# Normalizing the prompt's sliding-window probabilities on ScalarE in place of VectorE (Hymba decoder step, 8 cores)

## The chip, the cores and the metric

The kernel runs on the 8 cores of one Trainium2 chip. Each core runs the same program on its own 256 prompt tokens and its own 4 decode tokens. No core waits for another. The metric is the device time of the slowest core in microseconds. Of the engines, TensorE (PE) multiplies and transposes into PSUM, VectorE (DVE), ScalarE (ACT) and GpSimd (POOL) work element by element, and SyncE (SP) issues the transfers. Each engine runs its instructions in program order and is held to the others by semaphores.

## The reference

One decoder layer. The input projection feeds two groups of heads: an mLSTM with matrix memory, and sliding-window attention with 8 query heads and 2 key heads, window 128, a sink per head and a relative bias. Their outputs are joined, projected, normalized, and go through a SwiGLU feed-forward. The part that matters here is the softmax of the prompt's window attention:

```python
def sink_softmax(s, valid, sinks):
    snk = sinks.astype(jnp.float32).reshape(SWA_KV_HEADS, SWA_GROUP, 1, 1)
    s = jnp.where(valid, s, NEG_INF)
    mx = jnp.maximum(jnp.max(s, -1, keepdims=True), snk)
    p = jnp.exp(s - mx)
    return p / (jnp.sum(p, -1, keepdims=True) + jnp.exp(snk - mx))

def swa_prompt(q, k, v, sinks, rel_bias):
    ...
    s = jnp.einsum('bnqhgd,bnkhd->bnhgqk', qb, kk) * (SWA_HD ** -0.5) + rel_pos_bias(dist, rel_bias)
    p = sink_softmax(s, valid[None, :, None, None], sinks)
    o = jnp.einsum('bnhgqk,bnkhd->bnqhgd', p, vv).reshape(B, S, SWA_WIDTH).astype(q.dtype)
    ...
```

## The kernel before

Products in full precision are made of three reduced-precision matmuls (high by high, high by low, low by high; lines 663 to 665). ScalarE rounds each weight slab to its high part (`whi`, line 990, called through `round_behind`), GpSimd (line 514) and later VectorE (line 1512) subtract to get the low part. Four slabs are in flight. The order of the work on each engine is written out by hand.

The kernel goes through the prefix tokens for keys and values first (to about 160 us), then through projections of its own tokens (steps MK, SK, SV, SQ, MV, MQ, MO, eight products each), the heads, the output projection (WO), the feed-forward (F1, F2) and the last normalization.

The window attention of the prompt lies between the projections MV and MO. It has four stages: 2 blocks of 128 queries times 2 halves of four heads. Each stage goes through this chain:

- `window_scores` (PE, L774): scores of four heads, into banks 2 and 3.
- `window_max` (DVE, L1362 to L1368): adds the bias into `pw` (two buffers, by stage), takes the maximum, writes its negative `nmx` and the sink's exponent `snk`.
- `window_exp` (ACT, L1040, L1043): four exponentials of 128x256 in place, each with its sum to `psums`, then that of the sinks.
- `window_norm` (DVE, L1374 to L1376): sum, reciprocal and one multiplication 128x1024 of `pw` with the shares `snk`.
- `window_turn` (PE, L785): eight transposes of `pw` into banks 6 and 7, after `win_normed`.
- `window_copy`: ScalarE copies bank 6 to `ptw` (L990), then VectorE bank 7 (L1381), which waits for ScalarE's half.
- `window_values` (PE, L796) into bank 5, and `window_mix` (ACT, L990), which copies it to `mix`.

Between these lie the decode tokens' attention and the mLSTM's small products. They share one PSUM bank, called SLOT, in a fixed order: each use by PE (`through`) waits until the use before it has been taken out (`slot_taken`). The order around the change is: new_kv, decode_scores, decode_probs (L720), decode_values, v_tokens 0 and 1 (L740, taken out by ScalarE to `vtok`), scores 0 (L728, taken out by VectorE in `weigh_scores`), v_tokens 2, scores 1 to 3. TensorE runs scores 0 in the middle of projection MQ + 1.

On ScalarE, `from_slot` takes v_tokens 1 right behind `window_copy(1)`. On VectorE, `window_norm(0)` stands ahead of `window_max(1)`, and behind that come the three operations that normalize the decode probabilities (L1657 to L1659), for which L720 waits.

Of the kernel before, what the change touches and what calls it, by code (L numbers as in the profile page):

```python
# [17 lines left out]
ALU = mybir.AluOpType  # L18
ACT = mybir.ActivationFunctionType
AX = mybir.AxisListType  # L20

P = 128
# [30 lines left out]
SPAN = 2 * W  # L53
# [55 lines left out]
def slot(name, i=0):  # L109

    return SLOT_ORDER.index((name, i)) + 1
# [28 lines left out]
def bass_hymba_step(nc, io):  # L140
# [3 lines left out]
    def sem(name):  # L144
        return nc.alloc_semaphore(name)

    with ExitStack() as ctx:
# [43 lines left out]
        mx, nmx, snk, psums = (a.sb(n, [P, 2 * 8]) for n in "mx nmx snk psums".split())  # L191
# [26 lines left out]
        for n, width in (("k", KVW), ("v", VGW)):  # L218
# [41 lines left out]
        pw = e.sb("pw", [P, 2, 4, SPAN])  # L260
# [8 lines left out]
        pair = e.sb("pair", [P, 2, 2, T])  # L269
# [47 lines left out]
        heads_full, heads_sq, ssq_full, sq_sum, head_root, late_gates, head_mixed = (  # L317
            sem(n) for n in "heads_full heads_sq ssq_full sq_sum head_root late_gates head_mixed".split())
        kw_own, upd_full, upd_done = sem("kw_own"), sem("upd_full"), sem("upd_done")
        (win_full, win_max, win_snk, win_exp, win_normed, win_turned, win_copied, win_out, win_mixed, sv_turned, sv_tokens) = (  # L320
            sem(n) for n in "win_full win_max win_snk win_exp win_normed win_turned win_copied win_out win_mixed sv_turned sv_tokens".split())
        qb_ready, sw_max, sw_snk, sw_exp, sw_normed = (sem(n) for n in "qb_ready sw_max sw_snk sw_exp sw_normed".split())
        mix_hi, mix_split = sem("mix_hi"), sem("mix_split")
        silu_done, h_done, h_hi, h_split = sem("silu_done"), sem("h_done"), sem("h_hi"), sem("h_split")
# [60 lines left out]
        stages = [(c, hh) for c in range(OB) for hh in range(2)]  # L385
        stores = []

        with nc.Block() as block:
# [599 lines left out]
            def _(act):  # L988
                own = Ordered(act, act_own)
# [12 lines left out]
                def round_slab(s):  # L1002
                    if s >= STREAMED:
                        return
                    _, _, lo, hi = STREAM[s]
                    act.wait_ge(raw_in[s % RAW_SLOTS], 16 * (s // RAW_SLOTS + 2))
                    if s >= HI_SLOTS:
                        act.wait_ge(slab_done, STREAM[s - HI_SLOTS][1] + 1)
                    copy(whi[:, s % HI_SLOTS, 0:hi - lo], raw[:, s % RAW_SLOTS, 0:hi - lo]).then_inc(hi_done, 1)

                def round_behind(step):

                    round_slab(PLACE[step] + HI_SLOTS)
# [10 lines left out]
                def from_slot(dst, name, i=0, src=lambda b: b[:, 0:T]):  # L1024
                    act.wait_ge(slot_full, slot(name, i))
                    copy(dst, src(bank[SLOT])).then_inc(slot_taken, 1)

                def decays(h):

                    act.wait_ge(exponents_ready, 1)  # L1030
                    nc.scalar.activation(dcy[:, h, 0:2 * P], dcy[:, h, 0:2 * P], ACT.Exp, bias=ucol[:, 0, h:h + 1])
                    nc.scalar.activation(dcy[:, h, 2 * P:SMP], dcy[:, h, 2 * P:SMP], ACT.Exp, bias=ucol[:, 1, h:h + 1])
                    nc.scalar.activation(dcy[0:DT, h, SMP:SMP + DT], dcy[0:DT, h, SMP:SMP + DT], ACT.Exp, bias=ucol[0:DT, 2, h:h + 1]).then_inc(a_exp, 1)

                def window_exp(i):
                    c, pair = stages[i]
                    act.wait_ge(win_max, i + 1)
                    for n in range(4):
                        at = c * 8 + 4 * pair + n
                        nc.scalar.activation(pw[:, i % 2, n], pw[:, i % 2, n], ACT.Exp, bias=nmx[:, at:at + 1], accum_out=psums[:, at:at + 1])  # L1040
                    act.wait_ge(win_snk, i + 1)
                    at = slice(c * 8 + 4 * pair, c * 8 + 4 * pair + 4)
                    nc.scalar.activation(snk[:, at], snk[:, at], ACT.Exp).then_inc(win_exp, 1)  # L1043

                def window_copy(i):
                    act.wait_ge(win_turned, i + 1)
                    if i:
                        act.wait_ge(win_out, i)
                    copy(ptw[:, 0], bank[6][:]).then_inc(win_copied, 1)

                def window_mix(i):
                    c, pair = stages[i]
                    act.wait_ge(win_out, i + 1)
                    copy(mix[:, 4 + 2 * pair:6 + 2 * pair, c * P:c * P + P], bank[5][:, 0:SPAN].rearrange("p (r q) -> p r q", r=2)).then_inc(win_mixed, 1)
# [133 lines left out]
                own(nc.scalar.activation(sw[:], sw[:], ACT.Exp, bias=snmx[:, 0:1], accum_out=ssum[:, 0:1]))  # L1188
                act.wait_ge(sw_snk, 1)
                nc.scalar.activation(ssnk[:], ssnk[:], ACT.Exp).then_inc(sw_exp, 1)  # L1190
                for h in range(2, H):
                    round_behind(SQ + h)
                decays(2)
                window_exp(1)
                window_copy(0)
                decays(3)
                window_mix(0)
                window_exp(2)
# [1 line left out]
                from_slot(vtok[:, 0, :, 0:P], "v_tokens", 0, tokens)  # L1200
                round_behind(MQ)
                window_copy(1)
                from_slot(vtok[:, 1, :, 0:P], "v_tokens", 1, tokens)
                round_behind(MQ + 1)
                window_mix(1)
# [1 line left out]
                window_exp(3)  # L1207
                round_behind(MQ + 2)
                window_copy(2)
                round_behind(MQ + 3)  # L1210
                window_mix(2)
                window_copy(3)
# [32 lines left out]
                for step in range(WO, F1):  # L1245
# [7 lines left out]
                    if step - WO - 4 in range(3):  # L1253
                        i = step - WO - 4
# [30 lines left out]
            def _(dve):  # L1285
                own = Ordered(dve, dve_own)
# [18 lines left out]
                def take(step):  # L1305
                    slab_full(dve, step)
                    if step in (SK, SV):
                        ins = nc.vector.tensor_copy(skv[:, step - SK], acc(step))
                    elif SQ <= step < MV:
                        ins = nc.vector.tensor_scalar(projq[:, step - SQ], acc(step), SWA_SCALE, None, ALU.mult)  # L1310
                    else:
                        at = step - MK if step < SK else H + step - MV
                        ins = nc.vector.tensor_copy(proj[:, at], acc(step))
                    ins.then_inc(proj_taken, 1)
# [38 lines left out]
                def window_max(i):  # L1353
                    c, pair = stages[i]
                    dve.wait_ge(win_full, i + 1)
                    if i >= 2:
                        dve.wait_ge(win_turned, i - 1)
                    for r in range(2):
                        for gr in range(2):
                            n = 2 * r + gr  # L1360
                            at, hd = 4 * pair + n, gr * J + 2 * pair + r
                            ins = nc.vector.tensor_tensor_reduce(pw[:, i % 2, n], bank[2 + gr][:, r * SPAN:r * SPAN + SPAN], bias[:, c, hd],  # L1362
                                                                 1.0, sinks[:, at:at + 1], ALU.add, ALU.max, mx[:, c * 8 + at:c * 8 + at + 1])
                    own(ins)
                    s = slice(c * 8 + 4 * pair, c * 8 + 4 * pair + 4)
                    nc.vector.tensor_scalar(nmx[:, s], mx[:, s], -1.0, None, ALU.mult).then_inc(win_max, 1)
                    dve.wait_ge(win_max, i + 1)
                    nc.vector.tensor_tensor(snk[:, s], sinks[:, 4 * pair:4 * pair + 4], nmx[:, s], ALU.add).then_inc(win_snk, 1)  # L1368

                def window_norm(i):  # L1370
                    c, pair = stages[i]
                    s = slice(c * 8 + 4 * pair, c * 8 + 4 * pair + 4)
                    dve.wait_ge(win_exp, i + 1)
                    own(nc.vector.tensor_tensor(snk[:, s], snk[:, s], psums[:, s], ALU.add))  # L1374
                    own(nc.vector.reciprocal(snk[:, s], snk[:, s]))
                    nc.vector.tensor_tensor(pw[:, i % 2], pw[:, i % 2], snk[:, s].unsqueeze(2).broadcast_to([P, 4, SPAN]), ALU.mult).then_inc(win_normed, 1)  # L1376

                def window_copy(i):
                    dve.wait_ge(win_turned, i + 1)
                    dve.wait_ge(win_copied, 2 * i + 1)  # L1380
                    nc.vector.tensor_copy(ptw[:, 1], bank[7][:]).then_inc(win_copied, 1)  # L1381
# [182 lines left out]
                for i in range(2):  # L1564
                    last = nc.vector.tensor_copy(vs[:, NCH - 1, 2 * i:2 * i + 2, 0:P], bank[4 + i][:, 0:HALF].rearrange("p (h e) -> p h e", e=P))
# [85 lines left out]
                dve.wait_ge(sw_max, 1)  # L1651
                nc.vector.tensor_tensor(ssnk[:], sinkcol[:], snmx[:], ALU.add).then_inc(sw_snk, 1)
                take(MV + 1)
                window_norm(0)
                window_max(1)
                dve.wait_ge(sw_exp, 1)
                own(nc.vector.tensor_tensor(ssnk[:], ssnk[:], ssum[:], ALU.add))  # L1657
# [4 lines left out]
                dve.wait_ge(slot_full, slot("decode_probs"))  # L1662
                nc.vector.tensor_copy(pt1[:], bank[SLOT][:, 0:32])
                nc.vector.tensor_copy(pt2[:], bank[SLOT][0:DT, 32:64]).then_inc(slot_taken, 1)
                window_norm(1)
                take(MV + 3)
                window_max(2)
                dve.wait_ge(slot_full, slot("decode_values"))
# [4 lines left out]
                ins.then_inc(slot_taken, 1)  # L1673
                take(MQ)
                window_copy(1)
                window_norm(2)
                weigh_scores(0)
                take(MQ + 1)
                window_max(3)
# [2 lines left out]
                dve.wait_ge(states_in, 16)  # L1682
                sum_weights(0)
                window_copy(2)
                window_norm(3)
                weigh_scores(2)
                take(MQ + 3)
                sum_weights(1)
# [186 lines left out]
```

## Time and profile before

| | us |
|---|---|
| median of 3 runs | 542.29 (541.35 to 544.93) |
| the profiled execution | 542.34 |
| span of its slowest core | 540.6 |
| spans of its cores | 534.0 to 540.6 |
| PE busy | 515.1 (95%) |
| DVE busy | 299.8 (55%) |
| ACT busy | 203.5 (38%) |
| POOL busy | 177.5 (33%) |

Times in the trace are microseconds from the start of the span of core 0, the slowest. A row of a timeline is a run of instructions: its start, its duration, engine, line, operation, what it writes and reads, and in brackets how long the engine stood idle before it and who ended that. A duration holds the latency of the engine, so instructions in a row overlap a little. The granted clock is given as a share of TensorE's full 2.4 GHz.

### The profile page before, as it was taken

What the parts mean: (1) busy time and instruction counts of PE and PEld (TensorE: products, weight loads), DVE (VectorE), ACT (ScalarE), POOL (GpSimd) and SP (SyncE); (2) the same over time, 40 slices, a digit from 0 to 9 for tenths busy, and PEclk for the clock granted to TensorE, in tenths of its full rate; (3) what the DMA queues carried; (4) which work ended last, traced back from release to release, by engine and by line L of the source; (5) the groups of instructions that cost most, each with busy time, mean ns of one, the idle gap of its engine ahead of it and who ended that gap; (6) DMA issues with size and microseconds to landing.
All of it is one profiled execution on the core that took longest, in us unless ns stands there. A gap on an engine that the chain in (4) does not pass through costs nothing.

```text
span 540.6 us, 9317 instructions; the slowest of 8 cores (534.0 to 540.6 us)
## 1 busy us (share of the span) xinstructions
PE 515.1 (95%) x3798; PEld 484.2 (90%) x3798; DVE 299.8 (55%) x579; ACT 203.5 (38%) x336; POOL 177.5 (33%) x203
## 2 busy tenths in 40 slices
PE   9899999899999999999999998999999999999990
PEld 8798898888998899978888888999999999999980
DVE  3622210241212572476758697689897997556644
ACT  3602120221102322065456455345565645544422
POOL 0200000000000744045653483264655654443323
PEclk9999999999999999999999998999999999999996
DMA  7870235602310042335231553467756556566613
GB/s 217 279 193 9 79 40 79 146 11 80 118 40 1 0 143 95 88 125 162 79 113 55 163 158 104 118 176 199 202 180 192 172 182 186 157 175 181 184 55 79
DMA packets 26338, 67.79 MB, mean 125 GB/s; under 512 B 4156, under 2 KB 9240, under 8 KB 26168
## 3 DMA queue, kind: packets, MB, share of 16 engines
q1 hardware_dynamic: 26296, 67.20, 43.6%
q8 instruction: 30, 0.49, 0.4%
q14 instruction: 12, 0.10, 0.1%
HBM read 63.88 MB, written 3.44 MB: 125 GB/s over the span
## 4 chain that ended last, share of the span: by engine, by line
PE 81%; DVE 9%; DMA 3%; ACT 3%; issue 1%; SPq 1%; POOL 0%; ACTq 0%; DVEq 0%
PE psum L663 15%; PE psum L664 15%; PE psum L665 15%; PE psum L644 5%; PE psum L646 5%; PE psum L645 5%; PE psum L628 4%; PE psum L630 4%; PE psum L629 4%; PE psum L700 2%; DMA wkraw<-in_wK 2%; DVE dsq L1397 1%; DVE pw L1362 1%; DMA raw<-in_wO 1%; PE psum L796 1%
## 5 line engine op out<-in xcount | busy, mean ns | idle before, releaser
L514 POOL TENSOR_TENSOR wlo<-raw,whi 128x256 fp32r<-128x256 f32 x149 | 144.2, 985 | 319.9 <-ACT whi L990 319.8
L990 ACT ACTIVATE whi<-raw 128x1024 fp32r<-128x1024 f32 (+1 forms) x90 | 93.3, 1041 | 109.7 <-DMA raw<-in_wF 45.2
L663 PE MATMUL psum<-xgh,whi 128*128 128x262 f32 x352 | 101.1, 287 | 2.0 <-DVE xgl L1487 2.0
L664 PE MATMUL psum<-xgl,whi 128*128 128x262 f32 x352 | 100.6, 286 | 0.0
L665 PE MATMUL psum<-xgh,wlo 128*128 128x262 f32 x352 | 100.4, 285 | 0.0
L1512 DVE TENSOR_TENSOR wlo<-raw,whi 128x768 fp32r<-128x768 f32 (+1 forms) x73 | 76.2, 1046 | 40.4 <-ACT whi L990 40.1
L663 PEld LDWEIGHTS psum<-xgh,whi 128*128 128x128 f32 x352 | 67.2, 191 | 2.5 <-DVE xgl L1487 2.2
L664 PEld LDWEIGHTS psum<-xgl,whi 128*128 128x128 f32 x352 | 67.3, 191 | 0.0
L665 PEld LDWEIGHTS psum<-xgh,wlo 128*128 128x128 f32 x352 | 67.1, 191 | 0.0
L646 PE MATMUL psum<-wvh,xl 128*128 128x256 f32 x224 | 63.4, 283 | 0.0
L644 PE MATMUL psum<-wvh,xh 128*128 128x256 f32 x224 | 63.3, 283 | 0.0
L645 PE MATMUL psum<-wvl,xh 128*128 128x256 f32 x224 | 63.1, 282 | 0.0
L663 PE MATMUL psum<-hh,whi 128*128 128x260 f32 x176 | 50.1, 285 | 0.5 <-POOL wlo L514 0.5
L665 PE MATMUL psum<-hh,wlo 128*128 128x260 f32 x176 | 49.9, 283 | 0.0
L664 PE MATMUL psum<-hl,whi 128*128 128x260 f32 x176 | 49.7, 283 | 0.0
L628 PE MATMUL psum<-wkh,xh 128*128 128x512 f32 x112 | 44.7, 399 | 3.0 <-DVE wkl L1531 1.5
L630 PE MATMUL psum<-wkh,xl 128*128 128x512 f32 x112 | 44.3, 396 | 0.0
L629 PE MATMUL psum<-wkl,xh 128*128 128x512 f32 x112 | 44.3, 396 | 0.0
L1291 DVE TENSOR_TENSOR xl<-xraw,xh 128x512 fp32r<-128x512 f32 x28 | 17.8, 687 | 46.3 <-ACT xh L990 46.3
L1298 DVE COPY vs<-psum 128x256 f32<-128x256 f32 x26 | 9.8, 419 | 60.7 <-PE psum L646 60.7
L644 PEld LDWEIGHTS psum<-wvh,xh 128*128 128x128 f32 x224 | 42.3, 189 | 0.9 <-issue 0.6
L645 PEld LDWEIGHTS psum<-wvl,xh 128*128 128x128 f32 x224 | 42.2, 188 | 0.2
(326 smaller groups left out, 1066.7 us busy)
## 6 DMA issues: line engine op xcount, KB each, us to landing
raw<-in_wF SPq DMA_DIRECT2D x44, 512.0 KB, 4.5
raw<-in_w SPq DMA_DIRECT2D x16, 512.0 KB, 3.6
xraw<-in_xp SPq DMA_DIRECT2D x28, 256.0 KB, 4.9
raw<-in_wA SPq DMA_DIRECT2D x14, 512.0 KB, 3.9
raw<-in_wO SPq DMA_DIRECT2D x8, 512.0 KB, 3.6
raw<-in_w SPq DMA_DIRECT2D x8, 384.0 KB, 3.2
wvraw<-in_wV SPq DMA_DIRECT2D x4, 520.0 KB, 13.5
wkraw<-in_wK SPq DMA_DIRECT2D x4, 512.0 KB, 9.0
```

The lines of the kernel that those rows point to most:

```text
L514: ins = nc.gpsimd.tensor_tensor(wlo[:, s % RAW_SLOTS, part], raw[:, s % RAW_SLOTS, part], whi[:, s % HI_SLOTS, part].bitcast(F32), ALU.sub ...
L628: pe.matmul(out[:], x[:, k, tok], kvh[0][:, k], start=(k == 0), stop=False)
L629: pe.matmul(out[:], x[:, k, tok], kvl[0][:, k], start=False, stop=False)
L630: last = pe.matmul(out[:], r[:, k, tok], kvh[0][:, k], start=False, stop=(k == KD - 1))
L644: pe.matmul(out, x[:, k, tok], kvh[1][:, k, cols], start=(k == 0), stop=False)
L645: pe.matmul(out, x[:, k, tok], kvl[1][:, k, cols], start=False, stop=False)
L646: last = pe.matmul(out, r[:, k, tok], kvh[1][:, k, cols], start=False, stop=(k == KD - 1))
L663: pe.matmul(out, a_hi, xhi[:, k], start=first, stop=False)
L664: pe.matmul(out, a_hi, xlo[:, k], start=False, stop=False)
L665: return pe.matmul(out, a_lo, xhi[:, k], start=False, stop=final)
L990: copy = lambda dst, src, scale=1.0: nc.scalar.activation(dst, src, ACT.Copy, scale=scale)
L1512: nc.vector.tensor_tensor(wlo[:, s % RAW_SLOTS, part], raw[:, s % RAW_SLOTS, part], whi[:, s % HI_SLOTS, part].bitcast(F32), ALU.subtract) ...
```

## The change

The multiplication of the exponentials with the shares moves from VectorE to ScalarE. VectorE's `window_shares` keeps the sum and the reciprocal and signals a new semaphore, `win_shares`. ScalarE's new `window_norm` waits for it and scales each of the four heads by its own operation, a Copy with a factor per partition, in place; the last one signals `win_normed`. In ScalarE's program the four calls are put behind the decode exponentials (stage 0) and behind `window_copy(i - 1)` (stages 1 to 3). VectorE's calls stay where they were.

```diff
+                def window_norm(i):
+
+                    c, pair = stages[i]
+                    act.wait_ge(win_shares, i + 1)
+                    for n in range(4):
+                        at = c * 8 + 4 * pair + n
+                        last = nc.scalar.activation(pw[:, i % 2, n], pw[:, i % 2, n], ACT.Copy, scale=snk[:, at:at + 1])
+                    last.then_inc(win_normed, 1)
+
...
                 nc.scalar.activation(ssnk[:], ssnk[:], ACT.Exp).then_inc(sw_exp, 1)
+                window_norm(0)
                 for h in range(2, H):
                     round_behind(SQ + h)
                 decays(2)
                 window_exp(1)
                 window_copy(0)
+                window_norm(1)
                 decays(3)
                 window_mix(0)
                 window_exp(2)
...
                 round_behind(MQ)
                 window_copy(1)
+                window_norm(2)
                 from_slot(vtok[:, 1, :, 0:P], "v_tokens", 1, tokens)
...
                 window_copy(2)
+                window_norm(3)
                 round_behind(MQ + 3)
...
-                def window_norm(i):
+                def window_shares(i):
                     c, pair = stages[i]
                     s = slice(c * 8 + 4 * pair, c * 8 + 4 * pair + 4)
                     dve.wait_ge(win_exp, i + 1)
                     own(nc.vector.tensor_tensor(snk[:, s], snk[:, s], psums[:, s], ALU.add))
-                    own(nc.vector.reciprocal(snk[:, s], snk[:, s]))
-                    nc.vector.tensor_tensor(pw[:, i % 2], pw[:, i % 2], snk[:, s].unsqueeze(2).broadcast_to([P, 4, SPAN]), ALU.mult).then_inc(win_normed, 1)
+                    nc.vector.reciprocal(snk[:, s], snk[:, s]).then_inc(win_shares, 1)
...
-                window_norm(0)
+                window_shares(0)
...
```

The other three calls on VectorE are renamed in the same way.

## Rows read from the trace of the kernel before

**Rows 1.** The page: span, and the chain that ended last by engine.

```profile
span 540.6 us, 9317 instructions; the slowest of 8 cores (534.0 to 540.6 us)
...
PE 81%; DVE 9%; DMA 3%; ACT 3%; issue 1%; SPq 1%; POOL 0%; ACTq 0%; DVEq 0%
```

**Rows 2.** Waits of PE: who waited for whom, us in total, times, longest.

```profile
PE psum L663 <- DVE xgl L1487: 2.0, 1, 2.0
...
PE psum L720 <- DVE sw L1659: 1.1, 1, 1.1
PE psum L663 <- ACT gate L1064: 1.0, 1, 1.0
```

**Rows 3.** Timeline of PE, 231 to 250 us: start, duration, instruction, idle before.

```profile
231.01 1.14 PE L774 MATMUL psum<-skv,projq 64*128 64x256 f32 x8
...
235.04 1.03 PE L785 MATMUL psum<-ident,pw 128*128 128x128 f32 x8
237.22 0.22 PE L720 MATMUL psum<-ident,sw 32*128 32x32 f32 x1 [1.14 <-DVE sw L1659]
...
240.48 1.08 PE L796 MATMUL psum<-ptw,svtok 128*64 128x256 f32 x8
...
247.08 1.03 PE L785 MATMUL psum<-ident,pw 128*128 128x128 f32 x8
...
249.83 0.59 PE L728 MATMUL psum<-proj 128*128 128x256 f32 x2
```

**Rows 4.** Timeline of DVE, 232 to 239 us.

```profile
232.07 0.18 DVE L1375 RECIPROCAL snk<-snk 128x4 f32<-128x4 f32 x1
232.28 1.22 DVE L1376 TENSOR_TENSOR pw<-pw,snk 128x1024 f32<-128x1024 f32 x1
...
236.61 0.46 DVE L1659 TENSOR_SCALAR sw<-sw,ssnk 32x132 f32<-32x132 f32 x1
...
238.44 0.69 DVE L1381 COPY ptw<-psum 128x512 f32<-128x512 f32 x1 [1.03 <-ACT ptw L990]
```

**Rows 5.** Groups of ACT by form: shapes, count, busy us, mean ns, idle before.

```profile
L1122 ACT ACTIVATE x<-x,gb 128x260 f32<-128x260 f32 x8 | 4.7, 591 | 0.0
...
L1095 ACT ACTIVATE xgh<-x,gb 128x260 fp32r<-128x260 f32 x8 | 3.9, 509 | 6.3 <-DVE x L1417 6.3
...
L990 ACT ACTIVATE mixh<-mix 128x260 fp32r<-128x260 f32 x8 | 3.0, 412 | 5.8 <-DVE mix L1407 5.8
```

**Rows 6.** Timeline of ACT, 232 to 245 us.

```profile
232.37 2.03 ACT L990 ACTIVATE whi<-raw 128x1024 fp32r<-128x1024 f32 x2
...
235.69 0.51 ACT L1040 ACTIVATE pw<-pw,nmx 128x256 f32<-128x256 f32 x1 [0.42 <-DVE nmx L1366]
...
237.76 0.58 ACT L990 ACTIVATE ptw<-psum 128x512 f32<-128x512 f32 x1
...
244.64 0.51 ACT L1040 ACTIVATE pw<-pw,nmx 128x256 f32<-128x256 f32 x1 [2.65 <-DVE nmx L1366]
```

**Rows 7.** Timeline of ACT, 248 to 265 us.

```profile
248.31 0.58 ACT L990 ACTIVATE ptw<-psum 128x512 f32<-128x512 f32 x1
248.78 0.59 ACT L990 ACTIVATE vtok<-psum 128x512 f32<-128x512 f32 x1
...
263.66 1.06 ACT L990 ACTIVATE whi<-raw 128x1024 fp32r<-128x1024 f32 x1 [3.18 <-PE psum L665]
```

**Rows 8.** Timeline of DVE, 248 to 251 us.

```profile
248.98 0.69 DVE L1381 COPY ptw<-psum 128x512 f32<-128x512 f32 x1 [1.28 <-ACT ptw L990]
...
249.97 0.18 DVE L1375 RECIPROCAL snk<-snk 128x4 f32<-128x4 f32 x1
```

**Rows 9.** PE by stretch, core 0, then core 6: busy (matmuls), clock, DMA share, GB/s.

```profile
326.00:332.00 6.00, 5.95 (x32) 0.72 0.26 90
...
326.00:332.00 6.00, 6.00 (x45) 1.00 0.51 170
```

**Rows 10.** Waits of PE on core 5, 215 to 300 us.

```profile
PE psum L720 <- DVE sw L1659: 1.9, 1, 1.9
```

More of the change, by code:

```diff
@@ L319, in bass_hymba_step @@
         kw_own, upd_full, upd_done = sem("kw_own"), sem("upd_full"), sem("upd_done")
-        (win_full, win_max, win_snk, win_exp, win_normed, win_turned, win_copied, win_out, win_mixed, sv_turned, sv_tokens) = (
-            sem(n) for n in "win_full win_max win_snk win_exp win_normed win_turned win_copied win_out win_mixed sv_turned sv_tokens".split())
+        (win_full, win_max, win_snk, win_exp, win_shares, win_normed, win_turned, win_copied, win_out, win_mixed, sv_turned, sv_tokens) = (
+            sem(n) for n in "win_full win_max win_snk win_exp win_shares win_normed win_turned win_copied win_out win_mixed sv_turned sv_tokens".split())
         qb_ready, sw_max, sw_snk, sw_exp, sw_normed = (sem(n) for n in "qb_ready sw_max sw_snk sw_exp sw_normed".split())
@@ L1664, in _ @@
                 nc.vector.tensor_copy(pt2[:], bank[SLOT][0:DT, 32:64]).then_inc(slot_taken, 1)
-                window_norm(1)
+                window_shares(1)
                 take(MV + 3)
@@ L1675, in _ @@
                 window_copy(1)
-                window_norm(2)
+                window_shares(2)
                 weigh_scores(0)
@@ L1684, in _ @@
                 window_copy(2)
-                window_norm(3)
+                window_shares(3)
                 weigh_scores(2)
```

## The prediction

> **What bounds the kernel now.** I read the page first, then TensorE's waits, then the timelines of TensorE, ScalarE and VectorE around the changed stage, last the granted clock by stretch.
>
> The page gives a span of 540.6 us, and the chain that ended last belongs to TensorE for 81% [rows 1]. So a change on VectorE or ScalarE costs or gains only what it does to TensorE's stops. There are few: the table of waits names 1.1 us at L720 in the changed stage, and later 1.0 us on the gates and 2.0 us on the first split of the feed-forward input [rows 2].
>
> The stop at L720 (turning the decode probabilities) is the one that VectorE's multiplication causes. TensorE finished turning window 0 (eight transposes from 235.04, 1.03 us) and started L720 only at 237.22 [rows 3]. L720 waits for L1659, which VectorE ran at 236.61, behind the window maximum of stage 1, and that stood behind the multiplication L1376 (232.28, 1.22 us) [rows 4]. Everywhere else in this stage TensorE is fed in time: its values of window 0 start at 240.48 and its scores of head 0 (L728) at 249.83, with no idle time shown [rows 3].
>
> **What goes away on VectorE.** Four multiplications of 128x1024; the first took 1.22 us [rows 4]. Only the first has anybody late behind it. Without it, the maximum of stage 1 can begin when the shares are done (reciprocal 232.07 + 0.18 = 232.25) and the scores are there (231.01 + 1.14 = 232.15) [rows 3, 4], so some 1.2 us sooner. L1659 then ends near 235.87 in place of 237.07, before TensorE ends the turn at 236.07. The stop at L720 vanishes: TensorE is 1.1 us ahead there.
>
> **What is added on ScalarE.** Sixteen operations 128x256 with a factor per partition. No Copy with such a factor is in the trace. Nearest is the gain of xgh, Identity with a factor per partition, 128x260: 0.509 us. A Copy of that size with a constant took 0.412, an Identity with factor and bias per partition 0.591 [rows 5]. Operations in a row overlap: two roundings took 2.03 us where a single one takes 1.06, so 0.09 [rows 6, 7]. The next operation thus starts 0.42, 0.32 or 0.50 us behind. For 256 elements I take 0.40, so 1.6 us for four; the bounds are 1.3 and 2.0. No table load comes with it: the Copy to ptw at 237.76 already runs between Exps [rows 6].
>
> The Trainium skill, page "ScalarE: Activation LUTs", section "What ACT_TABLE_LOAD costs", charges each operand that is a pointer per partition 93 ns over an immediate. The rows agree for Identity (0.509 against 0.412), and no row shows it for Copy. By that rule the sum stays at my value; without the charge it would be the lower bound.
>
> **Stage 0.** ScalarE is free at 232.37, the shares are ready at 232.25 [rows 4, 6]. The four end near 234.06, still before TensorE wants to turn at 235.04 [rows 3]: no new stop there. What queues behind on ScalarE: two roundings of weights (for MQ+1 and MQ+2, first used more than 10 us later), decays, the exponentials of stage 1, then the copy of window 0 to ptw. The exponentials had 0.42 us idle ahead of them [rows 6], and their maximum now comes sooner, so the chain is late by 1.6 - 0.42 = 1.18 us: copy at 238.94 in place of 237.76. VectorE copies its half only after it: 238.44 + 1.18 = 239.62, ending 0.69 later at 240.31 [rows 4, 6]. TensorE, 1.1 us ahead, would want it near 239.3 and now stands about 1.0 us. It goes on near 240.33 in place of 240.48. So the saved stop is nearly all given back, and 0.15 us of the lead stay.
>
> **Stages 1 and 3.** Stage 1: ScalarE now waits for the shares, since VectorE makes them behind its own ptw copy and two small copies, then scales 1.6 us: done near 242.5. Its next big item, the exponentials of stage 2, had 2.65 us idle in front [rows 6], and between them lie only a decay and one copy. TensorE turns window 1 at 247.08 [rows 3]. Hidden. Stage 3: between the ptw copy and the rounding at 263.66 ScalarE idled 3.18 us [rows 7]; a wait of about 1.3 and 1.6 us of work fit in. Hidden, and if they did not fit, a rounding would be late that is read a product later.
>
> **Stage 2, where it hurts.** Here the added call stands between the copy to ptw (248.31) and the copy of the second value tokens to vtok (248.78) [rows 7]. TensorE's next use of the shared bank is scores of head 0, L728 at 249.83, which waits for that copy. The shares of stage 2 are ready only after VectorE's half of ptw (248.98) and the reciprocal (249.97 + 0.18 = 250.15) [rows 8]. ScalarE stands from 248.8 to 250.15, scales until the next may start at 251.75, and copies vtok until 252.34. TensorE stops from 249.83 to about 252.37: 2.54 us. Behind it on ScalarE are the rounding for MO and the mix copy, which wait for TensorE anyway and shift with it; VectorE's weighing of scores waits for L728 likewise. Nothing on the way to the gates (1.0 us wait) has slack to take it up, since every release there starts from a TensorE product.
>
> **Sum.** 2.54 - 0.15 = +2.4 us on the span. The profiled execution took 542.34 us with span 540.6, so 1.7 us lie outside it; the median of the three runs is 542.29. 542.34 + 2.4 = 544.7. With four operations at 1.3 us, both ScalarE chains get 0.3 shorter: +1.8. At 2.0 us both get 0.4 longer: +3.2.
>
> **Rivals.**
>
> *The clock falls after the new stop.* After the 2.0 us stop at the feed-forward input, the granted clock of core 0 averaged 0.72 from 326 to 332 us, and 32 matmuls ran where core 6, at 1.00, ran 45 [rows 9]: part of the stretch at 1.2 in place of 2.4 GHz. 13 matmuls of 6 us / 45 are 1.7 us; over the cores that fell I take 1.5. It fell on 4 of the 8 cores after much the same stop. Against it: core 5 stood 1.9 us at L720 [rows 10] and its clock stayed at full. A stop of 2.5 us is longer than these, so this is nearly even. Time: 544.7 + 1.5 = 546.2. The later fall may in turn go away on a core as its stop moves, which gives 1.5 back.
>
> The Trainium skill, page "TensorE: Matmul & The Clock Gate", section "Why this matters for your kernels", warns that idle gaps between bursts of matmuls bring back the lower clock. The 0.72 agrees; what it would give here is this rival's time.
>
> *Slower by over 1%, by the same mechanism lasting.* If the clock stays at half, each us loses 0.45 us (1.5 us over the 3.4 us that a mean of 0.72 over 6 us means at half). To add 5.4 us in all, 3.0 beyond the 2.4, it must last 6.6 us. The one fall in the feed-forward lasted about half of that, so this is unlikely. Time from 547.8.
>
> *Not slower: the lateness is taken up.* TensorE waits 1.0 us for gates and 2.0 us for the split later [rows 2]. If what ends those waits does not itself hang on the late products, 2.4 of 3.0 us would be absorbed and the time is 542.3. Against it: gates are products of TensorE, and the split stands behind the output projection's eight products. It decides only if both waits are free of them.
>
> *The change does not do what it says*, that is, VectorE's relief does not reach L720: then the 1.1 us stop stays and the values are late all the same, which adds at most 0.3 us; it lies inside the forecast's bounds.
>
> **Chances.** Forecast (+1.8 to +3.2, 544.1 to 545.5) 0.54; clock falls once more 0.32; over 1% slower 0.06; taken up 0.08. The range runs from 542.34 + 1.8 - 1.5 = 542.6 to 542.34 + 3.2 + 1.5 = 547.0. A measurement of this kernel can tell about 1% from no change, 5.4 us: faster 0.01, same 0.93, slower 0.06.
>
> **What would show it.** In the changed profile: no wait at L720; a wait of about 1 us at L796 on ptw and about 2.5 us at L728 on vtok; ScalarE's scaling 0.49 to 0.51 us each, its first idle ahead of the third group about 1.3 us, ended by a reciprocal; the multiplication gone from VectorE. I am wrong if L728 starts without a wait (ScalarE's order does not bind), if one scaling takes 0.41 or 0.59 us, or if the clock by stretch falls below 1.00 between 250 and 260 us.

## The result, and the profile after

The changed kernel took 546.39 us (median of 7 runs, 545.54 to 547.21) against 542.57 us for the kernel before (7 runs). The ratio is 1.0066, with a 95% interval from 1.005 to 1.0081. A second take, beside other runs of the kernel before, gave 1.0062 (1.0039 to 1.0085). The change costs 3.4 to 3.8 us, 0.6 to 0.7%; nothing is gained. Ratios leave out executions in which one die ran at a lower clock (medians of times do not), and a first take of the kernel called "before, GpSimd later" below (561.97 us, against 562.92 before) had no others and so has no ratio. Forecast was 544.7 with a range of 542.6 to 547.0, and the rival in which the clock falls once more gave 546.2.

The page after; the slowest core is now core 5, where it was core 0:

```profile
span 544.9 us, 9329 instructions; the slowest of 8 cores (539.8 to 544.9 us)
...
PE 518.1 (95%) x3798; PEld 485.7 (89%) x3798; DVE 295.9 (54%) x575; ACT 210.7 (39%) x352; POOL 173.1 (32%) x203
...
PE 75%; DMA 8%; DVE 8%; ACT 5%; issue 1%; SPq 1%; POOL 0%; ACTq 0%; DVEq 0%
```

VectorE is 3.9 us less busy, ScalarE 7.2 us more, and TensorE's share of the chain that ended last has gone from 81% [rows 1] to 75%. Work was moved off an engine that TensorE hardly waited for.

TensorE's waits after, core 5, from 215 to 345 us (us in total, times, longest):

```profile
PE psum L728 <- ACT vtok L990: 2.4, 1, 2.4
PE psum L663 <- DVE xgl L1499: 2.3, 1, 2.3
...
PE psum L796 <- DVE ptw L1393: 0.9, 1, 0.9
```

The wait at L720 is gone. Two are new, 0.9 us at L796 and 2.4 us at L728; both stand on all eight cores with these sizes (0.9 and 2.4). The rest is much as in [rows 2]: 1.0 us for the gates on every core, and 2.0 to 2.3 us for the split of the feed-forward input, before and after.

The stretch between them, by the chain that ended last (start, duration, what; core 5):

```profile
234.36 1.29 ACT pw L1051 x3
235.65 1.90 ACT whi L990 x2
...
238.43 1.97 ACT pw L1040 x8
240.49 0.49 ACT ptw L990
241.07 0.70 DVE ptw L1393
241.82 1.08 PE psum L796 x8
...
249.64 0.58 ACT ptw L990
250.31 0.69 DVE ptw L1393
...
251.30 0.19 DVE snk L1388
251.51 1.70 ACT pw L1051 x4
253.22 0.49 ACT vtok L990
253.75 1.22 PE psum L728 x2
```

In the kernel before this chain ran over VectorE's multiplication. Now it runs down ScalarE's queue: scaling of stage 0, the two roundings, decays, exponentials, the ptw copy; and then through VectorE's half of ptw and the shares, back to ScalarE's scaling and the vtok copy. Each is the sequence that the prediction added up.

What follows L728 differs by core. TensorE by stretch, 248 to 262 us: busy (matmuls), granted clock, DMA share, GB/s; first core 0, then cores 4 and 5:

```profile
248.00:262.00 14.00, 11.57 (x91) 1.00 0.21 70
...
248.00:262.00 14.00, 11.57 (x78) 0.88 0.17 63
...
248.00:262.00 14.00, 11.57 (x70) 0.76 0.25 87
```

Busy time is the same 11.57 us, and the work done in it is 91, 78 and 70 matmuls. On six of the eight cores the clock ran at 1.2 in place of 2.4 GHz behind the stop: on three for a stretch that brings the mean to 0.88, on three (1, 5 and 6) to 0.76. On cores 0 and 3 it did not fall.

Cores start this stage at different times, so I take its length: from the first scores of the window (L774) to the first head norm (L765). The instructions of these two lines (count, ns min/median/max, first and last start), kernel before, core 0:

```profile
L774 PE MATMUL psum<-skv,projq x32: 375/376/481, 226.5 to 254.1; 64*128 64x256 f32 x32
L765 PE MATMUL psum<-nsq,head_mean x8: 380/382/487, 275.8 to 293.1; 128*128 128x260 f32 x8
```

After, core 0, then core 5:

```profile
L774 PE MATMUL psum<-skv,projq x32: 376/376/480, 225.9 to 256.0; 64*128 64x256 f32 x32
L765 PE MATMUL psum<-nsq,head_mean x8: 380/382/487, 277.7 to 295.0; 128*128 128x260 f32 x8
...
L774 PE MATMUL psum<-skv,projq x32: 376/376/480, 228.1 to 261.0; 64*128 64x256 f32 x32
L765 PE MATMUL psum<-nsq,head_mean x8: 380/382/487, 282.8 to 300.0; 128*128 128x260 f32 x8
```

| kernel, cores | stage length, us | difference, us |
|---|---|---|
| before | 49.3 to 50.1 | |
| after, cores without a fall | 51.8, 51.8 | +2.5 on core 0, +1.7 on core 3 |
| after, mean clock 0.88 | 53.3, 53.4, 53.3 | 1.5 more than without |
| after, mean clock 0.76 | 54.8, 54.7, 54.8 | 3.0 more than without |

### The profile page after: what moved, and what is told of

Same layout as the page of the kernel before. It is cut to its first block, busy times and chain, and to the rows that moved or that the text cites. A ratio compares the mean times of both kernels' runs of the same rounds, so it can differ in the third digit from the quotient of the medians.

```text
span 544.9 us, 9329 instructions; the slowest of 8 cores (539.8 to 544.9 us)
## 1 busy us (share of the span) xinstructions
PE 518.1 (95%) x3798; PEld 485.7 (89%) x3798; DVE 295.9 (54%) x575; ACT 210.7 (39%) x352; POOL 173.1 (32%) x203
## 4 chain that ended last, share of the span: by engine, by line
PE 75%; DMA 8%; DVE 8%; ACT 5%; issue 1%; SPq 1%; POOL 0%; ACTq 0%; DVEq 0%
PE psum L663 15%; PE psum L664 14%; PE psum L665 14%; PE psum L644 4%; PE psum L646 4%; PE psum L645 4%; DMA xraw<-in_xp 4%; PE psum L628 4%; PE psum L630 4%; PE psum L629 4%; PE psum L700 2%; DMA wkraw<-in_wK 2%; DMA raw<-in_wO 1%; ACT pw L1040 1%; DVE dsq L1409 1%
## 5 line engine op out<-in xcount | busy, mean ns | idle before, releaser
L514 POOL TENSOR_TENSOR wlo<-raw,whi 128x256 fp32r<-128x256 f32 x149 | 138.1, 945 | 330.9 <-ACT whi L990 330.8
L1524 DVE TENSOR_TENSOR wlo<-raw,whi 128x768 fp32r<-128x768 f32 (+1 forms) x73 | 78.2, 1073 | 33.1 <-ACT whi L990 32.8
L663 PE MATMUL psum<-hh,whi 128*128 128x260 f32 x176 | 50.1, 285 | 0.5 <-POOL wlo L514 0.5
```

The lines of the kernel that those rows point to most:

```text
L514: ins = nc.gpsimd.tensor_tensor(wlo[:, s % RAW_SLOTS, part], raw[:, s % RAW_SLOTS, part], whi[:, s % HI_SLOTS, part].bitcast(F32), ALU.sub ...
L663: pe.matmul(out, a_hi, xhi[:, k], start=first, stop=False)
L1524: nc.vector.tensor_tensor(wlo[:, s % RAW_SLOTS, part], raw[:, s % RAW_SLOTS, part], whi[:, s % HI_SLOTS, part].bitcast(F32), ALU.subtract) ...
```

## The experiments

Theory: the new stop at L728 is ScalarE's queue, and the clock behind it costs as much again; the stop saved at L720 is given back at L796 by the same queue. Rivals: another engine sets L728; the clock costs the slowest core nothing; VectorE's relief is worth nothing.

Ratios are against runs of the kernel before on the same chip, which took 542.6 to 543.9 us at the median. In the column of stops a 0 stands for a wait that is not in the profile.

| kernel | us | ratio (95%) | stage length | stops of L720 / L796 / L740 / L728, core 0 |
|---|---|---|---|---|
| before | 542.57 | | 49.3 to 50.1 | 1.1 / 0 / 0.2 / 0 |
| after | 546.39 | 1.0066 (1.0050 to 1.0081) | 51.8 to 54.8 | 0 / 0.9 / 0.2 / 2.4 |
| after, second take | 546.39 | 1.0062 (1.0039 to 1.0085) | 51.8 to 53.4 | 0 / 0.9 / 0.2 / 2.4 |
| vtok copy first | 542.63 | 0.9983 (0.9969 to 0.9997) | 49.1 to 49.2 | 0 / 0.9 / 0.2 / 0 |
| and roundings later | 541.47 | 0.9962 (0.9947 to 0.9976) | 48.3 | 0 / 0 / 0.3 / 0 |
| after, TensorE kept busy | 545.59 | 1.0034 (1.0020 to 1.0047) | 51.8 to 51.9 | 0 / 0.9 / 0.2 / 0.2 |
| after, stage 0 on VectorE | 547.57 | 1.0067 (1.0045 to 1.0090) | 52.0 to 53.7 | 0.8 / 0 / 0.2 / 2.4 |
| before, roundings later | 542.27 | 0.9981 (0.9964 to 0.9997) | 48.8 to 48.9 | 0.2 / 0 / 0.6 / 0 |
| stage 0 alone on ScalarE, roundings later | 543.30 | 0.9990 (0.9974 to 1.0007) | 48.9 to 49.0 | 0 / 0 / 1.0 / 0 |
| before, GpSimd later | 543.61 | 0.9997 (0.9978 to 1.0016) | 48.4 to 49.8 | 0.2 / 0.6 / 0.2 / 0 |

**The vtok copy first.**

```diff
                 window_copy(1)
-                window_norm(2)
                 from_slot(vtok[:, 1, :, 0:P], "v_tokens", 1, tokens)
+                window_norm(2)
```

> The changed kernel with one thing moved: on ScalarE the copy of v_tokens 1 to vtok stands ahead of the scaling of stage 2, as it was in the kernel before relative to the ptw copy. Theory (the 2.43 us stop at L728 is the queue on ScalarE: wait for the shares and four scalings ahead of the vtok copy): the stop at L728 is gone, and with it the fall of the clock behind it; the stop at L796 (0.9 us) stays. Time back to the kernel before, less 0.15 us or more: 541.5 to 542.6, where the changed kernel takes 546.4. Rival (VectorE or the shared bank sets L728, or ScalarE is simply too full here): the stop only moves, to the turn of window 2 or the scores behind it, and 1 us or more of the 3.8 stays.

ScalarE's timeline on core 0 of this run:

```profile
248.37 0.58 ACT L990 ACTIVATE ptw<-psum 128x512 f32<-128x512 f32 x1
248.85 0.59 ACT L990 ACTIVATE vtok<-psum 128x512 f32<-128x512 f32 x1
250.25 1.71 ACT L1051 ACTIVATE pw<-pw,snk 128x256 f32<-128x256 f32 x4 [0.81 <-DVE snk L1388]
```

The four scalings take 1.71 us, as after the change, and now sit in time that ScalarE had idle. L728 starts at 249.90 without a wait, no core's clock falls there, and the whole 3.6 us are gone; the kernel even ends a little below the one before. The rival falls: one swap of two calls on ScalarE holds all of the loss.

**The roundings later as well.**

```diff
                 window_norm(0)
-                for h in range(2, H):
-                    round_behind(SQ + h)
-                decays(2)
                 window_exp(1)
                 window_copy(0)
+                for h in range(2, H):
+                    round_behind(SQ + h)
+                decays(2)
                 window_norm(1)
```

> As the run with the vtok copy first, and on ScalarE the two roundings (for MQ + 1 and MQ + 2) and the decays of head 2 stand behind the exponentials of stage 1 and the ptw copy of window 0, no longer between the scaling of stage 0 and those. Theory (the saved stop at L720, 1.1 us, is given back at L796 because the ptw copy is 1.2 us late on ScalarE): the stop at L796 goes too, and the kernel is 1.0 to 1.8 us faster than the kernel before (core 0 stood 1.1, core 1 1.8 us at L720): 540.8 to 541.6. Rival (the relief of VectorE is worth nothing to TensorE): as before, 542.6. A second rival: the later roundings starve TensorE at MQ + 1, a wait at L663 there on POOL.

TensorE's timeline, core 0:

```profile
235.65 1.03 PE L785 MATMUL psum<-ident,pw 128*128 128x128 f32 x8
236.62 0.24 PE L720 MATMUL psum<-ident,sw 32*128 32x32 f32 x1
...
239.88 1.08 PE L796 MATMUL psum<-ptw,svtok 128*64 128x256 f32 x8
```

No stop at L796 either, and no wait for GpSimd at MQ + 1. The stage is 48.3 us on every core. This is the version that beats both kernels: 0.38% below before, and, by the two ratios, about 1.0% below the change as made (1.0066 / 0.9962 = 1.0104).

**TensorE kept busy in the stop.**

```diff
-                projection(MQ + 1, lambda: through("scores", 0))
+                projection(MQ + 1, lambda: (pe.wait_ge(win_mixed, 1), keep_warm(10, bank[5]), through("scores", 0)))
```

> The changed kernel, with ten matmuls of ones into a bank that is free, ahead of L728: some 2.2 us of work with no use, in the 2.43 us for which TensorE stands there. The order on ScalarE is as in the changed kernel. Theory (the stop costs 2.4 us, and the clock that falls behind it another 1.5 us or more): the stop's own 2.4 us stay, the granted clock stays at 1.00 from 250 to 260 us on every core, 545.0 in place of 546.4, and less if the fall is 3 us on the slowest core: down to 543.9. Rival (the clock behind L728 costs the slowest core nothing, and 3.8 us are the stop and its consequences): 546.4 as before, or more.

TensorE on core 0 in this run (the ten matmuls stand as twenty records), and its granted clock behind the stop:

```profile
252.07 2.39 PE L803 MATMUL psum<-ones 128*128 128x128 f32 x20
254.67 0.70 PE L728 MATMUL psum<-proj 128*128 128x256 f32 x2 [0.20 <-ACT vtok L990]
...
250.00:262.00 12.00, 11.79 (x95) 1.00 0.28 90
```

L728 starts as late as in the changed kernel; what is different is what TensorE does meanwhile. The granted clock from 250 to 262 us is 1.00 on all eight cores, every stage takes 51.8 to 51.9 us, and the ratio falls from 1.0066 to 1.0034. So of the 0.66%, about half (1.85 us of 543.9) is the stop and half the clock behind it. The two ratios come from different takes, and the interval of this one (up to 1.0047) overlaps that of the second take of the changed kernel (from 1.0039); the stage lengths say the same more sharply.

**Stage 0 undone.** VectorE multiplies in stage 0, ScalarE in 1 to 3 (`window_norm(0)` dropped on ScalarE, `window_shares(0)` with the multiplication).

> The changed kernel with stage 0 alone undone: VectorE multiplies in stage 0, ScalarE in stages 1 to 3. Theory (in stage 0 the saved stop at L720 is nearly all given back at L796, 0.15 us on core 0; on cores that stood 1.8 us at L720 some 0.8): the wait at L720 comes back with 1.1 to 1.9 us, the one at L796 goes, L728 stays at 2.4: 546.5 to 547.2. Rival (ScalarE's extra 1.6 us in stage 0 is a large part of the 3.8 us): 545.0 or less.

TensorE's waits on core 1, 215 to 345 us:

```profile
PE psum L728 <- ACT vtok L990: 2.4, 1, 2.4
...
PE psum L720 <- DVE sw L1674: 1.1, 1, 1.1
```

The stop at L720 is back with 0.8 to 1.1 us (1.1 to 1.9 were expected), that at L796 is gone, and L728 is unchanged. The ratio of 1.0067 is that of the full change (547.6 us lie above what was expected because the kernel before took 543.9 on this chip): in the change as made, stage 0 moved a stop from one place to another and cost nothing that these runs can tell. On the cores without a fall of the clock (3, 4 and 6) the stage takes 52.0 to 52.1 us, in the change as made 51.8: the 0.2 us are the lead of 0.15 us that the prediction left to stage 0.

**What the kernel before gains from ScalarE's order alone.** The second run's order of ScalarE, put into the kernel before.

> The kernel before (VectorE multiplies in all four stages) with only ScalarE's order changed as in the second run: the two roundings and the decays of head 2 behind the exponentials of stage 1 and the ptw copy. Theory (the gain of that run needs the multiplication of stage 0 off VectorE, since VectorE's multiplication and the maximum behind it hold L720): the wait at L720 stays with 1.1 to 1.9 us, ratio to the kernel before 0.999 to 1.001. Rival (the gain came from ScalarE's order alone): ratio 0.996 to 0.997.

This went against the theory. The stop at L720 fell to 0.2 us, or was gone, on all eight cores, although VectorE still multiplies ahead of it:

```profile
PE psum L720 <- DVE sw L1659: 0.2, 1, 0.2
```

The ratio of 0.9981 lies between those of theory and rival, and its interval reaches into both; it is the wait that decides. VectorE's small operations, kernel before, core 0, with GpSimd's row:

```profile
233.49 5.58 POOL L514 TENSOR_TENSOR wlo<-raw,whi 128x256 fp32r<-128x256 f32 x8 [15.99 <-ACT whi L990]
...
235.16 0.50 DVE L1366 TENSOR_SCALAR nmx<-mx 128x4 f32<-128x4 f32 x1
235.69 0.64 DVE L1368 TENSOR_TENSOR snk<-sinks,nmx 128x4 f32<-128x4 f32 x1
```

The same with the roundings later:

```profile
236.08 0.17 DVE L1366 TENSOR_SCALAR nmx<-mx 128x4 f32<-128x4 f32 x1
236.28 0.16 DVE L1368 TENSOR_TENSOR snk<-sinks,nmx 128x4 f32<-128x4 f32 x1
...
236.72 0.28 DVE L1659 TENSOR_SCALAR sw<-sw,ssnk 32x132 f32<-32x132 f32 x1
...
239.97 6.55 POOL L514 TENSOR_TENSOR wlo<-raw,whi 128x256 fp32r<-128x256 f32 x8 [21.54 <-ACT whi L990]
```

Beside GpSimd's subtraction, three small operations take 0.50, 0.64 and 0.46 us [rows 4], together 1.60; before it starts they take 0.17, 0.16 and 0.28, together 0.61. That is 1.0 of the 1.1 us. On cores 1, 3 and 5, which stood 1.8 to 1.9 us at L720, a further one was caught; core 1 of the kernel before:

```profile
236.80 0.75 DVE L1657 TENSOR_TENSOR ssnk<-ssnk,ssum 32x1 f32<-32x1 f32 x1
237.58 0.15 DVE L1658 RECIPROCAL ssnk<-ssnk 32x1 f32<-32x1 f32 x1
```

On the other five cores L1657 took 0.14 us. So the 0.6 us more of these three cores are GpSimd's as well. The Trainium skill, page "SBUF — State Buffer", section "SBUF: two separate sides", says VectorE and GpSimd share a pair of ports, given to one of them for a whole instruction, for VectorE operations with two SBUF inputs or in a two-port mode. The rows agree for L1368 and L1657, which read two tiles, and for L1658, which reads one and kept its 0.15 us beside GpSimd; whether L1366 and L1659 ran in such a mode no row shows.

**GpSimd later, all else as before.** This takes the contention away without ScalarE's order. (The run before this one, in the expectation, is the first take named under the result.)

```diff
                 for s in range(HI_SLOTS, PLACE[MQ] + HI_SLOTS):
+                    if s == PLACE[MQ + 1]:
+                        pool.wait_ge(sw_normed, 1)
                     rest(s)
```

> The same kernel as in the run before this one (GpSimd's subtraction of the slabs of MQ + 1 and MQ + 2 after sw_normed, all else as in the kernel before), on a chip in its ordinary state. Theory: L720 stands 0.2 us in place of 1.1 to 1.9, the small VectorE operations take 0.17, 0.16 and 0.28 us, ratio to the kernel before 0.997 to 0.9995. Rival (ScalarE's order is what helped): L720 1.1 to 1.9 us, ratio 0.9995 to 1.001.

VectorE on core 0 of this run (line numbers are two higher), GpSimd, and TensorE's waits:

```profile
234.09 0.17 DVE L1368 TENSOR_SCALAR nmx<-mx 128x4 f32<-128x4 f32 x1
234.30 0.16 DVE L1370 TENSOR_TENSOR snk<-sinks,nmx 128x4 f32<-128x4 f32 x1
...
234.74 0.28 DVE L1661 TENSOR_SCALAR sw<-sw,ssnk 32x132 f32<-32x132 f32 x1
...
235.10 6.55 POOL L514 TENSOR_TENSOR wlo<-raw,whi 128x256 fp32r<-128x256 f32 x8 [18.66 <-DVE sw L1661]
...
PE psum L798 <- DVE ptw L1383: 0.6, 1, 0.6
...
PE psum L722 <- DVE sw L1661: 0.2, 1, 0.2
```

The theory's mechanism holds: same order on ScalarE, same multiplication on VectorE, and L720 waits 0.2 us or not at all on every core, in the first take too. What it is worth in time stays open: the ratio is 0.9997, in the rival's range, but its interval reaches far into the theory's, and the stage is 48.4 to 49.8 us against 49.3 to 50.1. On six of the eight cores L796 waits 0.3 to 0.9 us for ptw in its place. In the case of core 0, ScalarE had stood 0.7 and 0.6 us for the slabs of its two roundings, ahead of the same queue that delays ptw in the changed kernel.

**Stage 0 alone on ScalarE.** Stages 1 to 3 multiplied by VectorE, ScalarE in the order of the second run.

> Stage 0 alone on ScalarE, stages 1 to 3 multiplied by VectorE as before, with ScalarE's order of the second run (roundings and decays behind the ptw copy). Theory (all of the gain lies in stage 0, the other three stages move work that no one waits for): ratio to the kernel before as in the second run, 0.995 to 0.9975, no wait at L720, L796 or L728. Rival (VectorE's relief in stages 1 to 3 matters too): ratio 0.998 or more.

This fell as well: the waits at L720, L796 and L728 are gone, but L740 now waits 1.0 us on every core, the stage is 0.6 us longer than in the second run, and the ratio is 0.9990. TensorE's wait, then VectorE, core 0:

```profile
PE psum L740 <- DVE mix L1684: 1.0, 1, 1.0
...
238.41 1.56 DVE L1387 TENSOR_TENSOR pw<-pw,snk 128x1024 f32<-128x1024 f32 x1
...
243.54 0.49 DVE L1376 TENSOR_SCALAR nmx<-mx 128x4 f32<-128x4 f32 x1
244.07 0.64 DVE L1378 TENSOR_TENSOR snk<-sinks,nmx 128x4 f32<-128x4 f32 x1
```

GpSimd started at 238.15 here, and its eight pieces met VectorE's multiplication (1.56 in place of 1.23 us), which lengthened them (6.54 in place of 5.58). So they still ran when the small operations of stage 2 came, and the copy to mix that L740 waits for is queued behind them. With the multiplication of stage 1 on ScalarE (the second run) L740 waits 0.3. So VectorE's relief in stage 1 seems to be worth something too, by what it spares GpSimd; that link is read from these rows and was not tried by itself.

**The changed kernel again.**

> The changed kernel as it is, beside the others of this call, to have it on the chip and against the runs of the kernel before that these share. Theory: ratio 1.005 to 1.008 again; no stop at L720, 0.9 us at L796, 2.4 us at L728; the granted clock behind L728 below 1.00 on some of the cores and at 1.00 on others, and which ones differs from the first profile. Rival (the fall is bound to certain cores): the same six of eight, cores 0 and 3 staying at 1.00.

The ratio is 1.0062. TensorE by stretch, core 1:

```profile
248.00:262.00 14.00, 11.57 (x79) 0.88 0.15 51
```

Five cores fell (1, 2, 4, 5 and 7), and 0, 3 and 6 did not. Seven cores did the same in both takes; core 6 had fallen in the first one only, and core 1, at 0.76 there, is at 0.88. In the run with stage 0 undone, with the same stop of 2.4 us at L728, core 0 fell and core 4 did not. So which cores fall is not fixed, though core 3 fell in none of the three.

## Why the prediction was right, and where it was not

- *TensorE alone sets the end; a change pays by what it does to its stops:* right. 7 us more on ScalarE and 4 less on VectorE would say little; two stops and the clock behind one of them say nearly all. The prediction passed over a wait of 0.2 us at L740, which is the same after the change.
- *Four scalings cost 1.6 us:* right. They took 0.491 to 0.509 us each and 1.69 to 1.70 us for four.
- *L720's stop vanishes:* right. *Its cause is VectorE's multiplication:* wrong as put. It had two parts of about 1 us, the multiplication and GpSimd's subtraction beside VectorE's small operations. With GpSimd later the stop is 0.2 us or gone on every core, though VectorE still multiplies. The multiplication was never taken away by itself: that this alone would do as much on core 0 is an estimate, 1.2 us of work against a stop of 1.14. The row of L1659 (0.46 us where 0.28 is enough) was in the evidence and I did not ask why it was so long. In the changed kernel both parts go, since the scalings of stage 0 also put the roundings, and so GpSimd, later.
- *It is given back at L796, about 1.0 us:* right, 0.9, by the queue named.
- *Stages 1 and 3 are hidden:* right for the change as made; no wait in the trace belongs to them.
- *L728 stops for 2.54 us, net +2.4 on core 0:* right; the stop is 2.4 us on every core, and on core 0 without a fall the stage is 2.5 us longer. For cores such as 3, which stood 1.8 us at L720, it is 1.7.
- *The likeliest case is the one without a further fall of the clock (0.54 against 0.32):* wrong. This is the step by which the forecast of 544.7 misses 546.4. The fall came on six cores of eight, and its price was 1.5 us on three and 3.0 on three. Of the measured 3.6 us about half is the clock. A clock below 1.00 between 250 and 260 us is one of the signs that the prediction named for its being wrong. The rival with the fall gave 546.2, and that this lies so near is partly luck: it priced the fall at 1.5 us for the slowest core, and the slowest, core 5, paid 3.0 and had a span 2.7 us below the slowest one's before (537.9 against 540.6). Core 5, which had stood 1.9 us without a fall [rows 10], was weak evidence on a stop of 2.4 us; the 4 of 8 that fell after 2.0 us should have weighed more, as the slowest core counts and only one has to fall.
- *The later fall may go away in exchange:* it did on cores 2, 4 and 7, which now run at 1.00 there; it came on cores 3 and 5 instead, and core 5, with both falls, was the slowest.
- *A fall that lasts 6.6 us is unlikely (the rival of over 1%, 0.06):* undersized. On cores 1, 5 and 6 a mean of 0.76 over 14 us comes to 6.7 us at the lower level (an estimate from the mean), and their stage lost 3.0 us. The time stayed below 1% all the same, as cores 5 and 6 had the shortest spans before (537.9 and 534.0) and cores 1 and 5 had won 1.8 and 1.9 us at L720. In the second take no core fell for so long.
- *The lateness may be taken up (0.08):* it was not; the waits for the gates and the split are as long as before.

## What to carry to other kernels

Before work is moved to another engine, write down what stands behind it in that engine's queue, and which of those the bottleneck waits for; here one swap of two calls was worth 0.8%, a little more than the whole loss. Price a stop of TensorE as the stop and, with a chance, the clock behind it, on the slowest of the cores. And when a small operation in a row is longer than its like elsewhere, find who runs beside it: order on a third engine may remove the stop that the move was meant for.

## What the runs showed of the hardware

- After a stop of 2.4 us, TensorE's clock fell to its lower level on six of eight cores in one execution and on five in each of two others. The stage lost 3.0 us by it on three of these sixteen, and about 1.5 us on the rest. With the stop filled with matmuls of no use, no core's clock fell behind it in the one execution profiled.
- A VectorE operation on 128x4 elements that reads two tiles took 0.16 us alone and 0.58 to 0.65 beside GpSimd's subtraction. One of 128x1024 took 1.23 us alone and 1.44 to 1.56 beside it; GpSimd's eight pieces took 6.53 to 6.56 where they met it and some 5.58 where they did not. The four 128x256 operations that read PSUM in the window maximum took 0.47 to 0.49 us in both cases.
